# Turning four attention heads on VectorE instead of two, and output rows between the weighted values

**Profile.** The page is one execution under the profiler, slowest core; times in us unless marked ns, Lnnn a source line. Parts: engine busy times, 40 slices in busy tenths (PEclk is TensorE's granted clock), DMA queues, the critical chain, the costliest instruction groups (busy, mean ns, idle before and its releaser), DMA issues.

```text
span 265.7 us, 4213 instructions; the slowest of 8 cores (263.7 to 265.7 us)
## 1 busy us (share of the span) xinstructions
PE 258.2 (97%) x1639; PEld 225.3 (85%) x1639; DVE 197.1 (74%) x353; ACT 138.6 (52%) x213; POOL 35.0 (13%) x62
## 2 busy tenths in 40 slices
PE   8999999999999999999999999999999999999991
PEld 8788888899977787877899999989988988999880
DVE  1765443696889999996993659496986896878853
ACT  3765393726016566745710853573565347645732
POOL 1104400448081000031500030000000000000000
PEclk9999999999999999999999999999999999999997
DMA  5999999969401424117999799919999999992002
GB/s 117 325 247 276 298 324 316 330 176 333 154 10 72 158 79 138 47 54 223 301 305 327 281 276 345 316 42 276 315 324 322 313 339 339 331 309 106 2 0 79
DMA packets 19044, 59.30 MB, mean 223 GB/s; under 512 B 2000, under 2 KB 4432, under 8 KB 18384
## 3 DMA queue, kind: packets, MB, share of 16 engines
q1 hardware_dynamic: 18736, 58.75, 69.5%
q10 hardware_dynamic: 288, 0.27, 0.3%
HBM read 58.49 MB, written 0.52 MB: 222 GB/s over the span
## 4 chain that ended last, share of the span: by engine, by line
PE 95%; DMA 2%; ACT 1%; issue 0%; DVE 0%; SPq 0%; DVEq 0%; ACTq 0%
PE psum L585 39%; PE psum L591 17%; PE psum L823 15%; PE psum L655 7%; PE psum L792 6%; PE psum L753 3%; PE psum L687 2%; DMA x_raw<-in_xT 2%; PE psum L712 2%; PE psum L852 1%; PE psum L699 1%; PE psum L733 0%; PE psum L623 0%; PE psum L888 0%; PE psum L690 0%
## 5 line engine op out<-in xcount | busy, mean ns | idle before, releaser
L823 PE MATMUL psum<-x1g,gate_w 128*128 128x130 f32 x352 | 41.3, 275 | 0.0
L823 PEld LDWEIGHTS psum<-x1g,gate_w 128*128 128x128 f32 x352 | 40.6, 191 | 0.4
L1320 DVE TENSOR_TENSOR val_lo<-val_raw,val_hi 128x1024 fp32r<-128x1024 f32 (+1 forms) x24 | 26.0, 1131 | 15.8 <-ACT val_hi L1065 15.8
L585 PE MATMUL psum<-w_hi,x_hi 128*128 128x512 f32 x64 | 26.0, 406 | 0.0
L591 PE MATMUL psum<-x_hi,w_hi 128*128 128x512 f32 x64 | 24.6, 391 | 0.6 <-ACT x_hi L927 0.6
L585 PE MATMUL psum<-w_hi,x_lo 128*128 128x512 f32 x64 | 25.0, 391 | 0.0
L585 PE MATMUL psum<-w_lo,x_hi 128*128 128x512 f32 x64 | 24.9, 390 | 0.0
L591 PE MATMUL psum<-x_lo,w_hi 128*128 128x512 f32 x64 | 24.9, 389 | 0.0
L591 PE MATMUL psum<-x_hi,w_lo 128*128 128x512 f32 x64 | 24.9, 389 | 0.0
L1065 ACT ACTIVATE val_hi<-val_raw 128x1024 fp32r<-128x1024 f32 (+1 forms) x24 | 21.6, 976 | 0.0
L1274 DVE TENSOR_TENSOR_SCAN keep<-keep 128x1024 f32<-128x1024 f32 (+1 forms) x9 | 20.3, 2254 | 1.0 <-ACT keep L984 1.0
(11 more groups left out here) (179 smaller groups left out, 519.0 us busy)
## 6 DMA issues: line engine op xcount, KB each, us to landing
gate_w<-in_gate_w SPq DMA_DIRECT2D x22, 512.0 KB, 10.1
val_raw<-in_val_w SPq DMA_DIRECT2D x5, 2048.0 KB, 14.4
own_w<-in_own_w SPq DMA_DIRECT2D x10, 512.0 KB, 15.2
down_raw_a<-in_down_w SPq DMA_DIRECT2D x10, 512.0 KB, 6.8
down_raw_b<-in_down_w SPq DMA_DIRECT2D x10, 512.0 KB, 7.5
x_raw<-in_xT SPq DMA_DIRECT2D x16, 256.0 KB, 7.7
wk_raw<-in_wk SPq DMA_DIRECT2D x8, 256.0 KB, 7.6
xn_a<-in_xn SPq DMA_DIRECT2D x4, 512.0 KB, 8.2
```

Source lines behind the costliest of these rows:

```text
L585: ins = mm(dst, lhs[a], rhs[b], start=(first and n == 0), stop=(last and n == 2), **check)
L823: ins = mm(bank[4 + m % 2][:, i * 256:i * 256 + EXT], gate_w[:, (f + i) % TT, k, :], x1g[:, k, :], start=(k == 0 and i == 0), stop=(k == K ...
L1320: tt(val_lo[:, k, 0:n], val_raw[:, g % 2, k, 0:n], val_hi[:, k, 0:n].bitcast(F32), ALU.subtract).then_inc(s["val_low"], 1)
```

**Starting point.**

| what | before |
| --- | --- |
| time, median of 3 runs | 267.26 us (267.08 to 267.68) |
| profiled execution: its own time | 267.55 us |
| profiled execution: span of the slowest core | 265.7 us (all cores: 263.7 to 265.7) |
| TensorE (PE) busy | 258.2 us, 97% |
| VectorE (DVE) busy | 197.1 us, 74% |
| ScalarE (ACT) busy | 138.6 us, 52% |
| GpSimd (POOL) busy | 35.0 us, 13% |
| granted clock of TensorE, slowest core | 0.993 |
| DMA | 59.30 MB, 223 GB/s over the span |

**Computes.**

```python
h = rmsnorm(x, norm1_g)
c_a, c_g, p_in, q, k, v = split(h @ w_in)
y_conv = conformer_conv(...)       # GLU, causal conv 31, layernorm, swish, pointwise
y_pool = multiscale_pool(...)      # trailing means less the token, a map per group
# stick-breaking attention, for s < t:
# A[t, s] = sigmoid(z_ts) * prod_{s<j<t} (1 - sigmoid(z_tj));  y_attn = A @ v
x = x + concat(y_conv, y_pool, y_attn) @ w_out
h2 = rmsnorm(x, norm2_g)
val, gate = split(h2 @ ffn_up)
x = x + (val * gelu(causal_dwconv3(gate))) @ ffn_down
return rmsnorm(x, final_g)
```

**Change tried.** Heads 4 and 5 are turned by VectorE too, so `transposes(4)` and `transposes(5)` go from TensorE and `transposed_out(4)` and `(5)` from ScalarE. Two of the turned heads and the halo's attention lie in gate tiles 4 and 5 (`gate_w`) for a while, so those two tiles load once their copies are made. VectorE copies the blocks of heads 4 to 6 (48 copies), and ScalarE those of head 7 (16 copies, in portions of 3, 4 and 9). On TensorE the sums of the layer norm stand inside V6 and V7, and rows of the output projection stand ahead of AV0 and between the later weighted values. The two stores of the output share a semaphore.

```diff
 # SyncE
             for t in range(TT - 2):
                 sp.wait_ge(s["job_ready"], JOB[f"V{t}"] + 1)
-                load_gate(t)
+                if t < TT - 4:
+                    load_gate(t)
...
             load_gate(TT - 1)
+            sp.wait_ge(s["late_placed"], BLOCKS ** 2)
+            load_gate(TT - 4)
+            sp.wait_ge(s["late_placed"], 3 * BLOCKS ** 2)
+            load_gate(TT - 3)
             sp.wait_ge(s["halo_placed"], HALO_PLACED)
-            sp.wait_ge(s["late_placed"], LATE_PLACED)
+            sp.wait_ge(s["last_placed"], BLOCKS ** 2)
             load_val(1)
 # TensorE, in weighted_values(p)
+                elif p == PAIRS - 2:
+                    pe.wait_ge(s["late_placed"], 2 * BLOCKS ** 2)
                 elif p == PAIRS - 1:
-                    pe.wait_ge(s["late_placed"], LATE_PLACED)
+                    pe.wait_ge(s["late_placed"], 3 * BLOCKS ** 2)
+                    pe.wait_ge(s["last_placed"], BLOCKS ** 2)
...
-            transposes(4)
-            values(5, lambda: transposes(5))
+            values(5)
             pool_maps(0)
             halo_scores()
-            pe.wait_ge(s["ln_folded"], 1)
-            channel_sums("LN_SUM", sum2[:])
-            values(6)
+            values(6, centre)      # LN_SUM halfway
             pool_maps(1)
-            pe.wait_ge(s["ln_folded"], 2)
-            channel_sums("LN_VAR", var2[:])
-            values(7)
+            values(7, spread)      # LN_VAR halfway
...
+            mix_rows(0)
+            mix_rows(1)
             weighted_values(0)
             pointwise(0)
             weighted_values(1)
-            mix_rows(0)
+            mix_rows(2)
             pointwise(1)
+            mix_rows(3)
+            mix_rows(4)
             weighted_values(2)
-            mix_rows(1)
-            mix_rows(2)
+            mix_rows(5)
             weighted_values(3)
-            for n in range(3, KT):
-                mix_rows(n)
+            mix_rows(6)
+            mix_rows(7)
 # ScalarE
-            transposed_out(4)
-            transposed_out(5)
...
+            def place_last(count):
+                act.wait_ge(s["late_turned"], TURNED)
+                for i, b in islice(last_moves, count):
+                    dst, src = late_block(HEADS - 1, i, b)
+                    A(dst, src, ACT.Copy).then_inc(s["last_placed"], 1)
+
+            place_last(3)
             mix_out("AV1", 5)
+            place_last(4)
             mix_out("PW1", 1, bias=vcol("pw_b", 1))
+            place_last(9)
             mix_out("AV2", 6)
             mix_out("AV3", 7)
 # VectorE
             for u in range(HEADS):
                 stick(u)
                 taps(5)
+            dve.wait_ge(s["job_ready"], JOB[f"V{TT - 4}"] + 1)
+            turn_late(HEADS - 4)
+            dve.wait_ge(s["late_turned"], 1)
+            turn_late(HEADS - 3)
...
+            turn_late(HEADS - 2)
+            dve.wait_ge(s["late_turned"], 3)
+            turn_late(HEADS - 1)
             for i in range(2):
-                place_late(2)
                 dve.wait_ge(s["ln_affine"], 2 * i + 2)
                 tt(acc[:, i, 0, :], ln_sq[:, i, :], acc[:, i, 1, :], ALU.mult).then_inc(s["swish_done"], 1)
-            place_late(LATE_PLACED - 4)
+            for u in range(HEADS - TURNED, HEADS - 1):
+                for i in range(BLOCKS):
+                    for b in range(BLOCKS):
+                        nc.vector.tensor_copy(*late_block(u, i, b)).then_inc(s["late_placed"], 1)
```

More of the change, by code:

```diff
@@ L47 @@
 HKEYS = S - P
-LATE_PLACED = 2 * (P // HROWS) ** 2
-HALO_PLACED = 1 + PAIRS * (P // HROWS)
+BLOCKS = P // HROWS
+TURNED = HEADS // 2
+HALO_PLACED = 1 + PAIRS * BLOCKS
 EPS = 1e-6
@@ L220, in build, with take_rows, late_block @@
         x1sq = xog
+        take_halo = gate_w[:, TT - 3].rearrange("p k n -> p (k n)")
+        turned_late = {HEADS - 4: gate_w[:, TT - 4].rearrange("p k n -> p (k n)"), HEADS - 3: take[:, 0, :],
+                       HEADS - 2: take_halo, HEADS - 1: take[:, 2, :]}
+        turned_halo = take[:, 1, 0:HKEYS]
+        def take_rows(u):
+            return take[:, u % 4, :] if u < HEADS else take_halo[:, 0:HKEYS]
+        def late_block(u, i, b):
+            turned = turned_late[u].rearrange("p (t b r) -> p t b r", b=BLOCKS, r=HROWS)
+            return (aT[HROWS * b:HROWS * (b + 1), u, :, HALO + HROWS * i:HALO + HROWS * (i + 1)],
+                    turned[HROWS * i:HROWS * (i + 1), :, b, :])
         down_raw = [down_raw_a[:, 0, :], down_raw_a[:, 1, :], down_raw_b[:, 0, :], down_raw_b[:, 1, :]]
@@ L224, in build @@
             squared var_ready root_ready rstd_ready ones_rounded diag_ready row_ready row_read ones_set own_scaled own_ready own_read sig_done u_done halo_set conv_ready
-            pool_mean job_ready z_ready z_read stick_done tr_ready tr_read halo_placed late_placed
+            pool_mean job_ready z_ready z_read stick_done tr_ready tr_read halo_placed late_turned late_placed last_placed
             ln_centred ln_folded ln_squared ln_scaled ln_affine swish_done
@@ L238, in build @@
                             ("wk", KT), ("wv", W_SLOTS), ("xn", TT), ("own", OWN_SLOTS), ("wout", KT),
-                            ("gate", TT), ("val", 2), ("down", 4), ("xo", 1), ("fg", 1), ("y", 2)):
+                            ("gate", TT), ("val", 2), ("down", 4), ("xo", 1), ("fg", 1), ("y", 1)):
             dma[name] = [sem(f"{name}_loaded{n}") for n in range(slots)]
@@ L486, in _ @@
             sp.wait_ge(y_done[1], 1)
-            sp.dma_start(out[:, BANK:], fg[:, BANK:]).then_inc(dma["y"][1], 16)
-            for h in range(2):
-                sp.wait_ge(dma["y"][h], 16)
+            sp.dma_start(out[:, BANK:], fg[:, BANK:]).then_inc(dma["y"][0], 16)
+            sp.wait_ge(dma["y"][0], 32)
         @block.gpsimd
@@ L563, in _ @@
             pool.wait_ge(s["stick_done"], HEADS + 2)
-            turned = take[:, 1, 0:HKEYS].rearrange("p (t b r) -> p t b r", b=P // HROWS, r=HROWS)
+            turned = turned_halo.rearrange("p (t b r) -> p t b r", b=BLOCKS, r=HROWS)
             for p in range(PAIRS):
-                for b in range(P // HROWS):
-                    pool.wait_ge(s["halo_placed"], 1 + p * (P // HROWS) + b)
+                for b in range(BLOCKS):
+                    pool.wait_ge(s["halo_placed"], 1 + p * BLOCKS + b)
                     rows = turned[HROWS * p:HROWS * (p + 1), :, b, 0:2 * HALO].rearrange("p t (a c) -> p a t c", c=HALO)
@@ L741, in weighted_values @@
                 if p == 0:
-                    pe.wait_ge(s["tr_read"], 2 * (HEADS - 2))
+                    pe.wait_ge(s["tr_read"], 2 * (HEADS - TURNED))
                     pe.wait_ge(s["halo_placed"], HALO_PLACED)
@@ L767, in _, with centre, spread @@
             values(4, lambda: transposes(3))
-            transposes(4)
-            values(5, lambda: transposes(5))
+            values(5)
             pool_maps(0)
             halo_scores()
-            pe.wait_ge(s["ln_folded"], 1)
-            channel_sums("LN_SUM", sum2[:])
-            values(6)
+            def centre():
+                pe.wait_ge(s["ln_folded"], 1)
+                channel_sums("LN_SUM", sum2[:])
+            def spread():
+                pe.wait_ge(s["ln_folded"], 2)
+                channel_sums("LN_VAR", var2[:])
+            values(6, centre)
             pool_maps(1)
-            pe.wait_ge(s["ln_folded"], 2)
-            channel_sums("LN_VAR", var2[:])
-            values(7)
+            values(7, spread)
             def mix_rows(n):
@@ L977, in squeeze @@
                 act.wait_ge(s["z_ready"], u + 1)
-                if u >= 4:
+                if TURNED <= u < HEADS:
                     act.wait_ge(s["tr_ready"], 2 * (u - 3))
@@ L982, in squeeze @@
                 z = psum[:, b:b + 2, :].rearrange("p b n -> p (b n)")[:, 0:n]
-                A(take[:, u % 4, 0:n], z, ACT.Sigmoid, scale=SCALE)
+                A(take_rows(u)[:, 0:n], z, ACT.Sigmoid, scale=SCALE)
                 A(keep[:, u % 2, 0:n], z, ACT.Sigmoid, scale=-SCALE).then_inc(s["z_read"], 1)
@@ L1026, in _ @@
             squeeze(8)
-            warm_up(ACT.Sqrt)
             for i in range(2):
@@ L1033, in _ @@
                 A(ln_sq[:, i, :], acc[:, i, 0, :], ACT.Square).then_inc(s["ln_squared"], 1)
+            warm_up(ACT.Sqrt)
             values_out(6)
@@ L1050, in _ @@
             mix_out("PW0", 0, bias=vcol("pw_b", 0))
+            last_moves = iter([(i, b) for i in range(BLOCKS) for b in range(BLOCKS)])
+            def place_last(count):
[4 more added lines that the diff above has]
+            place_last(3)
             mix_out("AV1", 5)
+            place_last(4)
             mix_out("PW1", 1, bias=vcol("pw_b", 1))
+            place_last(9)
             mix_out("AV2", 6)
@@ L1274, in stick, with turn_late @@
                 own.done(nc.vector.tensor_tensor_scan(back, back, back, 1.0, ALU.mult, ALU.bypass))
-                rows = take[:, u % 4, 0:n - 1]
```

(16 more changed lines are left out.)

**Predicted.** The prediction took TensorE to bound the kernel where the change acts. Its sum was 267.26 us plus 1.77 us for the later residual add, giving 269.0 us, within 268.0 to 270.2.

**Effect.** Slower: a run takes 1.3% more time than it did.

| | before | after |
| --- | --- | --- |
| time, median | 267.47 us (267.08 to 268.01) | 271.24 us (270.54 to 271.44) |
| profiled execution: its own time | 267.55 us | 271.31 us |
| span of the slowest core | 265.7 us | 269.5 us |
| TensorE busy | 258.2 us, 97% | 259.2 us, 96% |
| VectorE busy | 197.1 us | 203.6 us |

Both medians are of four executions. The kernel became slower: ratio 1.0134, 95% interval 1.0114 to 1.0154, which is 3.8 us. The forecast was 269.0 us within 268.0 to 270.2; the direction came out and the size did not. TensorE does 16 transposes less, which is 1.74 us, and is nevertheless busy for 1.0 us more, a first sign that something else than waiting is in play.

What follows compares the result with a forecast made beforehand.

Steps and rivals of the forecast that it cites:

- TensorE bounds the kernel, and 16 transposes less save 1.74 us: On TensorE, which sets the end: 16 transposes go, 1.74 us, so output-projection rows could end at 154.23 instead of 155.97.
- The copies are in time, barely: Ahead of the last weighted values: VectorE's 48 copies at 0.315 us take 15.1 us, ending near 148.1; values start at 148.65.
- The two late gate tiles are in time: Loads of two gate tiles: they have until the third gate pair, over 10 us after their issue.
- The last weighted values hold the high parts, these the low parts, these the residual add, and everything moves by 1.77 us: Behind the weighted values: they end at 150.58, low parts at 156.51, where the add begins, 1.77 us later than before.
- TensorE idles about 3 us, from the first gate pair on everything moves by +1.77 us: Behind the output rows: TensorE idles about 3 us awaiting the add; no later idle time absorbs the +1.77 us.
- The slow side of the range: Copies slower than 0.315 us would hold the last weighted values and add to the sum one for one; up to 270.2 us.

**Why the prediction was right in direction and too small in size.**

The measured loss is 3.8 us (267.47 to 271.24 us). Its main cause is the place of the last weighted values (AV3): with two rows of the output projection behind them instead of five, TensorE runs out of work and waits 3.3 us for the residual add, which stands on VectorE behind the low parts of the first value weights. Less the 1.74 us of transposes saved, this costs 1.6 us. And during that wait, or right behind it, the granted clock fell to half on five of the eight cores of the profile, which costs 2.4 us more. With the idle stretch filled by 13 small products, everything else unchanged, the kernel took 268.88 us, against 267.29 us for the kernel before beside it.

- **"TensorE bounds the kernel, and 16 transposes less save 1.74 us": right.** With the residual add taken ahead of most low parts, the first gate pair began 1.75 to 1.8 us earlier than in the kernel before, counted from each core's first transpose.
- **"The copies are in time, barely": right.** They were sized at 0.315 us each and took 0.314 us; VectorE finished 0.9 us before the last weighted values, ScalarE 3.1 us before them. The view of the waits has a single wait of TensorE in this region, and it isn't for a copy.
- **"The two late gate tiles are in time": right.** TensorE never waited for them in the profile, and the kernel with them and with the add moved was faster than before (266.3 us).
- **"The last weighted values hold the high parts, these the low parts, these the residual add, and everything moves by 1.77 us": right.** The chain of the kernel after goes that way step by step. The first gate pair began 1.7 us late on all eight cores, and with the clock held (13 filler products) the time was 1.6 us above the kernel before run beside it (267.29 us). In the kernel before, with nothing changed but the place of these values, the pair began 3.3 us late, 1.6 us more than the 1.74 us of transposes that the kernel after saves, and the kernel took 271.32 us: the order does it, not the heads that are turned elsewhere.
- **"TensorE idles about 3 us, from the first gate pair on everything moves by +1.77 us": the idle time was right (3.3 us), and this is the step that failed.** The sum priced the wait by the shift of the work behind it and let that work run at its old speed; it has no term for the clock, and gives no reason for that. The trace shows 0.50 of full speed, 1.2 GHz, behind the idle stretch: the first gate pair took 6.64 us on the slowest core, where it takes 3.81 us at 2.4 GHz. That is up to 2.8 us more on one core, and since the metric is the slowest of eight, the unluckiest core counts.
- **The slow side of the range rested on copies slower than 0.315 us each**, and they took 0.314 us. It ended at 270.2 us, 1.0 us short of what was measured, and the clock, which took the kernel past it, was not among its reasons.

The Trainium skill, "TensorE: Matmul & The Clock Gate", section "HAM oscillation — how this bites in real kernels", tells of the same thing in another kernel: the matmuls wait for data, the gate takes the clock back to half rate, and the next batch starts slow. By that rule the loss is larger than the shift alone, and the trace agrees: clock 0.50 behind 3.3 us of idle time, and 1.00 with 0.4 us of it.

Why three of the eight cores kept their clock through an idle stretch of the same length is not settled. Which cores have the lower mean clock changes from one execution to the next, but each of the four executions of the kernel after has at least one core with a mean granted clock of 0.986 (270.54 to 271.44 us), where the lowest of any core with the stretch filled is 0.992.

**What to carry to other kernels.**

Moving a producer later in the busiest engine's order isn't free even if it is ready in time: follow what waits for it on the other engines, and compare the length of that chain (here 7 us from the end of the weighted values to the first gate pair) with the work that is left to cover it (here 3.8 us of output rows). Price a new idle stretch of TensorE twice, once for the shift and once for the work behind it at the lower clock, and take the worst core. An engine's freed time can also vanish by the order of a second one: the same change gave 267.56 us with the residual add ahead of all four chunks of low parts and three of them (3.5 us) ahead of the gate taps, and 266.3 us with one chunk ahead of the add and two (2.3 us) ahead of the taps. In both TensorE waited 1.1 us for the sum of squares.

**What the runs showed of the hardware.**

- An idle stretch of 3.3 us ahead of the gate pair brought the clock down to 1.2 GHz on five of eight cores in one execution, and not on the other three. The gate pair then took 5.3 to 6.6 us instead of 3.8 us. In the kernel before with only the last weighted values moved, a stretch of 3.2 us did so on six of eight, and the pair took 5.5 us on them. With 2.9 us of the 3.3 us filled by small products, no core fell.
- A float32 product of 128 columns, two matmuls in the profile, took 0.223 us in an unbroken row (5.80 us for 26), a float32 transpose of the same size 0.109 us (0.87 us for 8).
- ScalarE took 0.43 to 0.44 us for a copy of 32x256 (3.93 us for 9), VectorE 0.314 us.
